# Moving eight tokens from gathered expert rows to the dense expert sweep of a PEER layer

**Trace summary.** How to read it: one execution, slowest core, us unless ns; L and a number is a source line. 1 busy time by engine, 2 the same in 40 slices (tenths; PEclk the granted TensorE clock), 3 DMA queues, 4 the chain that set the end, 5 groups by cost and what they waited for, 6 DMA issues and landing times.

```text
span 1456.2 us, 28163 instructions
## 1 busy us (share of the span) xinstructions
PE 1396.0 (96%) x10866; PEld 1296.5 (89%) x10866; DVE 1146.7 (79%) x2287; ACT 771.0 (53%) x1576; POOL 390.4 (27%) x421
## 2 busy tenths in 40 slices
PE   7999999998999999999899999899999999999998
PEld 6668998878889988797689999899999999999998
DVE  5676996788678888867667899567777699999897
ACT  5785886753355555666453211243434366665665
POOL 7620001000300000000100032589887333242340
PEclk9999999999999999999999999989999999999999
DMA  7305554651469999652344699989999999999995
GB/s 251 95 26 175 181 169 150 190 181 40 162 226 332 315 323 340 233 173 86 119 142 146 185 338 343 342 308 362 360 358 358 320 346 363 362 359 359 344 349 176
DMA packets 100003, 363.47 MB, mean 250 GB/s; under 512 B 11152, under 2 KB 11152, under 8 KB 99744
## 3 DMA queue, kind: packets, MB, share of 16 engines
q1 hardware_dynamic: 67536, 244.45, 48.5%
q0 software_dynamic: 24560, 89.95, 17.1%
q10 hardware_dynamic: 7776, 27.27, 5.3%
HBM read 360.58 MB, written 1.05 MB: 248 GB/s over the span
## 4 chain that ended last, share of the span: by engine, by line
PE 71%; DVE 15%; DMA 6%; ACT 4%; issue 3%; POOL 0%; DVEq 0%; ACTq 0%
PE ps L613 69%; DVE w_lo L1334 4%; DMA arena<-in_peer_v 4%; DVE arena L1334 3%; DVE arena L1340 2%; ACT arena L2225 2%; DMA arena<-in_u_rows,arena 2%; ACT w_hi L2228 2%; DVE arena L2090 1%; DVE arena L1337 1%; PE ps L819 1%; DVE act_hi_lo L1334 1%; DVE arena L1947 1%; DVE arena L1945 1%; DVE arena L1944 0%
## 5 line engine op out<-in xcount | busy, mean ns | idle before, releaser
L1334 DVE TENSOR_TENSOR w_lo<-arena,w_hi 128x512 fp32r<-128x512 f32 x680 | 454.6, 688 | 157.1 <-ACT w_hi L2228 151.8
L2228 ACT ACTIVATE w_hi<-arena 128x512 fp32r<-128x512 f32 x680 | 415.8, 625 | 286.1 <-PE ps L613 198.3
L613 PE MATMUL ps<-act_hi_lo,w_hi 128*128 128x256 f32 (+1 forms) x2496 | 553.3, 314 | 11.5 <-DVE w_lo L1334 3.9
L613 PE MATMUL ps<-arena 128*128 128x176 f32 (+9 forms) x4858 | 478.4, 279 | 21.6 <-issue 8.7
L613 PEld LDWEIGHTS ps<-arena 128*128 128x128 f32 (+3 forms) x4858 | 452.7, 164 | 43.5 <-issue 21.4
L613 PE MATMUL ps<-act_hi_lo,w_lo 128*128 128x176 f32 (+1 forms) x1760 | 455.2, 259 | 0.1
L613 PEld LDWEIGHTS ps<-act_hi_lo,w_hi 128*128 128x128 f32 x2496 | 420.3, 190 | 20.2 <-issue 6.7
L613 PEld LDWEIGHTS ps<-act_hi_lo,w_lo 128*128 128x128 f32 x1760 | 335.6, 191 | 0.2 <-issue 0.2
L613 PE MATMUL ps<-w_hi,act_hi_lo 128*128 128x512 f32 (+2 forms) x960 | 303.5, 391 | 10.6 <-DVE w_lo L1334 5.0
L1334 DVE TENSOR_TENSOR arena<-arena 128x512 f32<-128x512 f32 (+17 forms) x298 | 183.9, 625 | 64.4 <-ACT arena L2225 56.9
L613 PEld LDWEIGHTS ps<-w_hi,act_hi_lo 128*128 128x128 f32 x960 | 180.2, 189 | 54.4 <-issue 13.2
(11 more groups left out here) (104 smaller groups left out, 681.0 us busy)
## 6 DMA issues: line engine op xcount, KB each, us to landing
arena<-in_w_ff SPq DMA_DIRECT2D x128, 512.0 KB
arena<-in_peer_u SPq DMA_DIRECT2D x128, 512.0 KB
arena<-in_peer_v SPq DMA_DIRECT2D x128, 512.0 KB
arena<-in_w_ada ACTq DMA_DIRECT2D x48, 512.0 KB, 6.8
arena<-in_w_glu SPq DMA_DIRECT2D x16, 512.0 KB
arena<-in_peer_wq SPq DMA_DIRECT2D x16, 512.0 KB
arena<-in_w_in SPq DMA_DIRECT2D x12, 512.0 KB
arena<-in_w_conv SPq DMA_DIRECT2D x12, 512.0 KB
```

Source lines behind the costliest of these rows:

```text
L613: return e.matmul(o, l, r, start=start, stop=stop)
L1334: return e.tensor_tensor(o, a, b, op)
L2228: return e.activation(o, a, ACT.Copy)
```

**Old kernel.**

| | before |
|---|---|
| median of 3 runs (lowest to highest) | 1464.48 us (1458.05 to 1466.27) |
| profiled execution, its time / its span | 1458.05 / 1456.2 us |
| PE, PE weight load, DVE busy | 96%, 89%, 79% |
| ACT, POOL busy | 53%, 27% |
| moved by DMA | 363.47 MB, mean 250 GB/s |
| chain that ended last | PE 71%, DVE 15%, DMA 6%, ACT 4%, issue 3% |

**Reference program.**

```python
def peer_ffn(h, wq, keys, u_tab, v_tab):          # per chunk ht of tokens
    q = (ht @ wq).reshape(t, PEER_HEADS, 2, PEER_DK)
    sa = jnp.einsum('thd,hnd->thn', q[:, :, 0], keys[0])
    sb = jnp.einsum('thd,hnd->thn', q[:, :, 1], keys[1])
    ...                                           # two top-16 lists, then the top 16 of their sums
    g = jax.nn.softmax(top, axis=-1)
    a = jax.nn.gelu(jnp.einsum('thkd,td->thk', u_tab[eidx], ht))
    return jnp.einsum('thk,thkd->td', g * a, v_tab[eidx])
```

**Change tried.**

`ND` goes from 176 to 184, so 80 row tokens become 72: 32, 32 and 8 in three groups. A pass of the last group now does eight tokens, 16 rows of each at a time, instead of 16 tokens with 8 rows each, and the masks that lay those rows out change with it. There are 144 passes instead of 160, and 46 spread steps instead of 44. `N_BETWEEN` goes from 23 to 20, so 4 passes instead of 7 stand between the picking and the spread steps, 74 instead of 71 go beside the spread steps, and 50 instead of 66 beside the down sweep.

```diff
--- before.py
+++ after.py
@@ -21,7 +21,7 @@
 NHL = 4
 AHEAD = 3
 N_EARLY = 50
-ND = 176
+ND = 184
 
 OFF_X = 0
 OFF_RING = 32768
@@ -47,7 +47,7 @@
 
 SML, SMN = small_layout()
 OFF_ST = OFF_SM + SMN
-NST = 472
+NST = 448
 OFF_SCR = OFF_ST + NST
 WORDS = OFF_SCR + 512
 
@@ -494,16 +494,16 @@
     row_h = [V(SCO + 2048, 1024), V(SCO + 3072, 1024), V(128 * ND, 1024)]
     row_acc, row_out = row_h, V(0, 8, 256)
 
-    ROW_SUMS = {(24, 0): (0, 16), (58, 0): (1, 48)}
-    ROW_FIRST = (0, 32, 64, 80)
+    ROW_SUMS = {(24, 0): (0, 8), (58, 0): (1, 40)}
+    ROW_FIRST = (0, 32, 64, 72)
     N_ROWS = ROW_FIRST[3]
     row_at, row_g, row_a = [stat(f"rows {n}", N_ROWS) for n in ("at", "gates", "products")]
-    part_rows, part_own, part_sum = sm("cmask"), sm("bones")[:, 0:8], sm("bones")[:, 8:72]
+    part_rows, part_own, part_sum = sm("cmask"), sm("bones")[:, 0:16], sm("bones")[:, 16:80]
     part_h = V(12288, 8, 128)
 
     passes = [("u", p) for p in range(N_ROWS)] + [("v", p) for p in range(N_ROWS)]
     nth = {x: n for n, x in enumerate(passes)}
-    N_PASS, N_FIRST, N_BETWEEN, N_LATE, N_ONES = len(passes), 16, 23, 94, 3
+    N_PASS, N_FIRST, N_BETWEEN, N_LATE, N_ONES = len(passes), 16, 20, 94, 3
     U_COPY = N_EARLY + 4
 
     def row_group(p):
@@ -1181,7 +1181,7 @@
             if k == 0:
                 e.wait_ge(*rows_v["pass", nth["v", ROW_FIRST[g + 1] - 1]])
             mm(ps[k][:, o:o + n], row_acc[g][:, 128 * k:128 * k + 128],
-               sm("i32") if g < 2 else part_sum[:, 48:64], False, False)
+               sm("i32") if g < 2 else part_sum[:, 56:64], False, False)
 
         def row_sums(g, at):
             for k in range(8):
@@ -2054,12 +2054,12 @@
                     new, cols = slice(32 * sg, 32 * sg + 32), slice(32 * sg, 32 * sg + 32)
                     stt(row_a[new, s], RIA[1][old, cols], 128.0, RIA[0][old, cols], ALU.mult, ALU.add)
                     e.tensor_copy(row_g[new, s], RIA[2][old, cols])
-            s = slice(64, 80)
-            own, three = V(OFF_HN + 512, 3, 8, 16), V(OFF_HN + 896, 3, 16)
+            s = slice(64, 72)
+            own, three = V(OFF_HN + 512, 3, 16, 8), V(OFF_HN + 896, 3, 8)
             e.wait_ge(*mm_done["parts"])
             for m in range(3):
-                ins = tt(own[:, m], pb(7, 3, 128)[:, m, :].rearrange("p (a b) -> p a b", a=8),
-                         B(part_own.unsqueeze(2), [128, 8, 16]), ALU.mult)
+                ins = tt(own[:, m], pb(7, 3, 128)[:, m, :].rearrange("p (a b) -> p a b", a=16),
+                         B(part_own.unsqueeze(2), [128, 16, 8]), ALU.mult)
             ins.then_inc(bank[7].sem, 1)
             e.wait_ge(*bank[7]["parts"])
             for m in range(3):
@@ -2742,8 +2742,8 @@
             for t in (1, 0):
                 for n in range(PICK_EXP[t]):
                     if t == 1 and n == PICK_ROWS - 2:
-                        copy(part_h.rearrange("p k (a b) -> p k a b", a=8),
-                             B(hT5[:, :, ND:ND + 16].unsqueeze(2), [128, 8, 8, 16])).then_inc(*copied("part input"))
+                        copy(part_h.rearrange("p k (a b) -> p k a b", a=16),
+                             B(hT5[:, :, ND:ND + 8].unsqueeze(2), [128, 8, 16, 8])).then_inc(*copied("part input"))
                     if t == 1 and n == PICK_ROWS + 4:
                         rows_of_h()
                     yield
@@ -3110,7 +3110,7 @@
         for c in (6, 2):
             e.wait_ge(*mm_done["group_wide", c])
         e.dma_start(part_rows, T["part_rows"]).then_inc(parts_in, 16)
-        e.dma_start(sm("bones")[:, 0:72], T["part_own"]).then_inc(parts_in, 16)
+        e.dma_start(sm("bones")[:, 0:80], T["part_own"]).then_inc(parts_in, 16)
 
         def gather(n):
 
@@ -3285,9 +3285,9 @@
     u = a["peer_u_2"][0].reshape(128, 128, 8, 128)
     r["peer_u"] = u.transpose(1, 3, 2, 0).reshape(128, 128, 1024)
     r["peer_v"] = a["peer_v_2"][0].reshape(128, 128, 1024).transpose(1, 0, 2)
-    r["part_rows"] = (p[:, None] == ND - 128 + p[None, :] % 16).astype(f)
-    r["part_own"] = np.concatenate([p[:, None] // 16 == np.arange(8)[None, :],
-                                    ND - 128 + p[:, None] % 16 == np.arange(64)[None, :]], 1).astype(f)
+    r["part_rows"] = (p[:, None] == ND - 128 + p[None, :] % 8).astype(f)
+    r["part_own"] = np.concatenate([p[:, None] // 8 == np.arange(16)[None, :],
+                                    ND - 128 + p[:, None] % 8 == np.arange(64)[None, :]], 1).astype(f)
     r["u_rows"] = a["peer_u_2"][0].reshape(128, 128, 1024).transpose(1, 0, 2).reshape(16384, 1024)
     r["v_rows"] = r["peer_v"].reshape(16384, 1024)
     return {k: np.ascontiguousarray(v) for k, v in r.items()}
```

**Estimate beforehand.** It took TensorE to pace the up sweep after its start, and TensorE, VectorE and DMA to be close in the down sweep. Terms +5.5 - 8 + 10 + 10 - 9 gave +8.5 us, taken as +3: 1467 us, range 1454 to 1481.

**Effect.** The edit cost 0.65% of the run time.

The change makes the kernel slower: 1476.03 us (8 runs, 1473.51 to 1480.44) against 1465.95 us before (8 runs, 1458.05 to 1472.65), a ratio of 1.0065 with a 95% interval of 1.0048 to 1.0084, or some 9.5 us. The profiled execution after has a span of 1468.7 us against 1456.2; the one before was the fastest of its eight, and the one after (1470.63 us) is faster than all of its eight, so the two profiles tell where the time went and the medians how much.

A forecast was written before the change was run, and what follows sets the result against it.

The forecast's parts named there:

- Columns of the up sweep: Up sweep: eight more columns per dense matmul cost about 13 ns, 8 us after the first 54 units; two spread steps 2 us.
- Columns of the down sweep: Down sweep: 16 and 8 more columns cost an estimated 10 ns for each of 1,024 matmul pairs, 10 us.
- The rival in the prediction: Down sweep: 134 ns is per instruction, so added columns are free, about 1455 us; faster by over 0.5% had chance 0.26.
- a hole in TensorE's work: Ahead of the spread steps: moving three passes away closes a TensorE wait and the slow clock behind it, some 8 us gained.
- the last correction: Whole sum: +8.5 us lowered to +3, because some early columns should hide in the waits left there.
- Stalls of the down sweep: Down sweep: stalls beyond 134 ns a matmul add up to about 10 us, of which 9 were expected back.
- 134 ns: Down sweep: time per matmul once gathers are over, 262 in 35 us, against 146 ns while gathers run.
- a sum of +8.5: Whole kernel: the terms +5.5 - 8 + 10 + 10 - 9, in us, before the last correction.
- the early columns: Up sweep, first 54 units: eight more columns in each dense matmul, priced at 5.5 us.

**Why the loss was larger than forecast.**

The forecast was 1467 us, 3 us more than the 1464.48 known then, with a range of 1454 to 1481; the measured median is 1476.03, and the loss against the kernel before is about 9.5 us, 0.65%. The range held it, but it is nearly three times as wide as that loss, and a loss of over 0.5% had been given a chance of 0.29 against 0.45 for no clear change.

The main cause: the eight tokens add columns to every matmul of both dense sweeps, and from the fourth spread step on (the first that stands behind all the passes between picking and spreading) those columns are paid, while the row passes that were taken away ran in the shadow of TensorE. Widening the dense sweeps alone, with all 160 passes kept, already made the kernel 1.0068 (1.0043 to 1.0094) of before, the whole of the measured 1.0065 (1.0048 to 1.0084). Taking away the 16 passes alone, with the new schedule, gave 0.9974 (0.9945 to 1.0003), a gain that is not clear of none.

- **Columns of the up sweep, priced at 13 ns for eight in a float32 matmul: right where TensorE sets the pace.** From the fourth spread step to the first down matmul the kernel takes 204.7 us before and 214.6 after, where 10 us had been forecast, 2 of them for two more spread steps. Four other runs with 184 columns took 214.8 to 215.6 us, two others with 176 took 207.2 and 207.3, so the price, spread steps included, is 7 to 11 us.
- **Columns of the down sweep, priced at 10 ns for the 24 that a pair of matmuls gains: right.** Pairs start 280 instead of 270 ns apart (four in 1.12 and 1.08 us; the medians over all 1,024 pairs are 280 and 271), and with the late gathers taken out of both kernels the sweep takes 292.3 and 283.5 us, a difference of 8.9. The rival in the prediction, a fixed cost per instruction that would hide the columns, is ruled out. By the Trainium skill ("TensorE: Matmul & The Clock Gate", the section "Step-by-step: what each phase is for") one column of the moving operand enters the array each cycle; at 2.4 GHz, the level that the granted clock of 1.00 stands for, 24 columns would be 10 ns, an estimate from that page, and the starts agree.
- **Ahead of the spread steps: two sizes were wrong and cancelled.** The prediction added 5.5 us for wider early matmuls and took 8 off for a hole in TensorE's work. The wider matmuls cost nothing there (163.0 us with them alone, 163.6 before), as they fill idle time of TensorE (9.9 us before, 6.1 with them), and moving three passes out of it is worth 2 to 4 us (160.6 us in all four runs with the passes moved, at either width; 162.6 to 164.7 in the four without). The forecast net was -2.5, the measured one -3.0. One hole had been entered both as a gain of 8 us and, in the last correction, as a place for the columns to hide.
- **Stalls of the down sweep: the step that failed.** The prediction put the stalls before at 10 us and took 9 of them back for the 16 passes, so that the sweep would have cost 1 us net; it cost 6.6. The 10 us agree with the runs (293.3 us, and 283.5 without the late gathers), but not with their own working: at 134 ns for each of 2,048 matmuls the sweep would take 274 us, 19 less than it did, and the 35 us from which those 134 ns were read, as free of gathers, still had three of them issued in it. So this agreement is luck. That fewer passes would give 9 us back was wrong: with 50 passes instead of 66 beside it, the sweep at the old width took 293.6 us, as before. The passes taken away did spare ScalarE waits for weight units (58.5 us in 42 waits, where there had been 78.6 in 74), but the sweep became no shorter by it. The fall from 9.8 to 7.5 us of stalls came with the wider columns and not with the passes, since with all 66 passes at the new width they were 7.6 us; one more execution of the new width had 3.9, so that fall is no firmer than 4 us.
- **The last correction, from a sum of +8.5 to a forecast of +3: half of one.** It took the early columns off because they should hide, and they did. But it left standing the 8 us for the same hole, of which 2 to 4 were there, and the 9 us of stalls. The sum itself came close to the measured +9.5 us, but by errors that offset each other: the early columns were booked 5.5 us too high and the hole 4 to 6 us too large, and of the 5.6 us that the down sweep lost beyond its share, the medians show only a part (the stretches of the two profiled executions differ by 11.8 us in all).
- **Output: not in the sum.** From the first output transpose to the end the two profiled executions took 8.1 and 6.4 us. Six other runs took 6.4 to 8.0, two of them with 72 row tokens 7.4 and 7.8, so that difference is not shown to come from the change.

What the stalls are made of is read from the chain and was not tested by itself: a weight unit has to land, be cut by ScalarE and then by VectorE before its place in the ring of four can be loaded again. With 128 units in 299.9 us four of them last about 9.4 us, of which the landing alone takes 6.0 us in the median and up to 8.5 us (the records of those loads in the changed kernel). The chain of the changed kernel shows that loop: ScalarE's cut, a pass of VectorE in front of the low cut, then the next landing.

```profile
1361.62 0.64 ACT w_hi L2228
1362.89 1.28 DVE arena L1340
1364.17 0.62 DVE w_lo L1334
1364.80 6.95 DMA arena<-in_peer_v
1371.78 0.64 ACT w_hi L2228
```

Either remedy cures it: no late gathers, or passes on 16 columns, both 292.3 us instead of 299.9. A loop with just too little slack would explain why either is enough. Why a quarter fewer passes makes the stalls no shorter stays open; a longer ring or another spacing of the passes was not tried.

By the Trainium skill ("Perfetto Trace Analysis", the section "Identifying the Most-Contended Engine") the busy share of matmuls does not tell how close TensorE is to its limit. This case agrees: TensorE was busy for 74.88 of 75 us in a stretch of the down sweep after, with 527 matmuls in it, while the unstalled pace of 280 ns a pair would place some 535 there.

**What to carry to other kernels.**

When work is moved from one path to another, price both by a run of each side alone: here the columns added cost 10 us by themselves, and the 16 passes and 8.4 MB removed gave at most a few, though VectorE was busy for 79% of the span and the DMA share was 0.94 in 75 us of the down sweep. Stalls found beside a kind of work need not shrink with its amount: take it out altogether, and take out its partner, before counting on a part. And a hole in the pacing engine can be spent only once, either closed by moving the work that holds it or filled with more of the engine's own work.

**Not expected.**

Taking away either the late gathers or most of VectorE's work in the late row passes gave the same down sweep to within 0.1 us (292.34 us both), where I had thought that only one of them could matter.
